# An encoder layer: the in-projection as seven block products per pair of column tiles and pair of token blocks, x transposed by the host

## What was changed

The in-projection works on pairs of column tiles and pairs of token blocks. A pair of tiles (256 columns), the two halves of the 1024 rows of `w_in` and two blocks of 512 tokens form a 2x2 by 2x2 product of blocks; it is taken as seven block products of 12 matmuls, where eight were needed. Four sums of weight blocks are made by VectorE for each step, and four sums of blocks of u once for each half of the tokens. VectorE combines the seven products into four results. The first four column tiles of the first 1024 tokens are taken plainly, while the sums of u are made; 22 steps of seven products follow, ten for the first half of the tokens and twelve for the second. The second half's blocks of u are made by VectorE and GpSimd during the first eight steps, kept in device memory, and loaded over the first half's blocks at the turn. The host lays x out transposed (beside x by rows, which is still read for the mean squares), the weights by pairs, and the gain by partitions; no transposes are left on TensorE in the front, and the inverse roots are spread over the partitions by 16 small matmuls. The convolution takes half of the tokens at a time and keeps edges from half to half. Buffers and semaphores are renamed or moved accordingly.

```diff
+PAIRS = ((0, 1), (2, 3), (4, 5), (6, 7), (8, 9), (10, 11), (16, 20), (17, 21), (12, 13), (18, 22), (19, 23), (14, 15))
+KIND = ("q", "q", "k", "k", "v", "v", "gated", "gated", "out", "gated", "gated", "out")
+PLAIN_TILES = 4
+STEP_PAIRS = (2, 3, 6, 7, 8, 9, 10, 11, 4, 5) + tuple(range(12))
+N_STEPS = len(STEP_PAIRS)
+TURN = 10
...
+        PRODUCT_BANK = (0, 1, 2, 3, 0, 2, 3)
...
+            for j in range(4):
+                sp.dma_start(row_tiles[j][:, :], x_rows[j * P:(j + 1) * P, :]).then_inc(row_loaded[j], 16)
+            sp.dma_start(u_raw[0][0][:, :, :], x_first[0, 0]).then_inc(x_loaded[0][0], 16)
+            load_pair(0)
+            sp.dma_start(u_raw[0][1][:, :, :], x_first[0, 1]).then_inc(x_loaded[0][1], 16)
...
+            def load_next(k):
+                sp.wait_ge(pair_ready, 7 * (TURN - 1) + k + 1)
+                if k == 0:
+                    sp.wait_ge(block_stored, 16 * 12)
+                    sp.wait_ge(sum_stored, 16 * 16)
+                sp.dma_start(u_slot[k][1][:, :, :].bitcast(FP32), u_dram[k]).then_inc(block_placed[k], 16)
...
+            b11, b21, b12, b22 = (u_raw[b][kh][:, :, :] for b in range(2) for kh in range(2))
+            t1, t2, t3, t4 = (u_sum[k][:, :, :] for k in (3, 1, 2, 5))
+            pool.wait_ge(u_ready, 4)
+            pool.wait_ge(sumsq_ready, 8)
+            nc.gpsimd.tensor_tensor(t1, b12, b11, ALU.subtract).then_inc(u_summed, 1)
+            pool.wait_ge(u_summed, 1)
+            nc.gpsimd.tensor_tensor(t2, b22, t1, ALU.subtract).then_inc(u_summed, 1)
+            pool.wait_ge(u_summed, 2)
+            nc.gpsimd.tensor_tensor(t4, b21, t2, ALU.subtract).then_inc(u_summed, 1)
+            nc.gpsimd.tensor_tensor(t3, b22, b12, ALU.subtract).then_inc(u_summed, 1)
+
+            def make_blocks(i):
+
+                if i == 0:
+                    pool.wait_ge(plain_ready, 8)
+                else:
+                    pool.wait_ge(sum_stored, 64 * i)
+                pool.dma_start(piece[:, :, :, :], x_second[i]).then_inc(piece_loaded, 16)
+                inverse_root(8 + 2 * i)
+                inverse_root(9 + 2 * i)
+                pool.wait_ge(u_ready, 4 + i + 1)
+                p11, p21, p12, p22 = (piece[:, b, 4 * kh:4 * kh + 4] for b in range(2) for kh in range(2))
+                at = slice(i * P, (i + 1) * P)
+                for k, block_of_u in ((0, p11), (4, p21), (6, p22)):
+                    pool.dma_start(u_dram[k][:, :, at], block_of_u).then_inc(block_stored, 16)
+                pool.wait_ge(block_stored, 48 * (i + 1))
...
+                for k, sum_of_u in ((3, p11), (2, p12), (1, p22), (5, p21)):
+                    pool.dma_start(u_dram[k][:, :, at], sum_of_u).then_inc(sum_stored, 16)
...
+            def split_pair(s, k):
+                raw = pair_raw[s % 2]
+                src = (raw[:, 0, 0:4], pair_sum[:, 1], pair_sum[:, 2], pair_sum[:, 0], raw[:, 0, 4:8], raw[:, 1, 4:8], pair_sum[:, 3])[k]
+                dve.wait_ge(pair_hi, 7 * s + k + 1)
+                nc.vector.scalar_tensor_tensor(pair_w[k][1][:, :, :], src, weight_scale(STEP_PAIRS[s]), pair_w[k][0][:, :, :].bitcast(FP32),
+                                               ALU.mult, ALU.subtract).then_inc(pair_lo, 1)
+
+            def make_u_2(s):
+                dve.wait_ge(pair_ready, 7 * s + 2)
+                dve.wait_ge(first_copied, s + 1)
+                nc.vector.tensor_tensor(u_2_f[:, :], projected[:, 1], u_2_f[:, :], ALU.add).then_inc(mixed_out, 1)
...
+            def front_step(s):
+                later = s + 1 < N_STEPS
+                if s < 8 and s % 2:
+                    mean(8 + s)
+                if s == TURN:
+                    split_next(4)
+                if later:
+                    split_pair(s + 1, 0)
+                    sum_pair(s + 1, 1)
+                make_u_2(s)
+                convolve(s)
+                if later:
+                    split_pair(s + 1, 1)
+                if s == TURN:
+                    split_next(6)
+                make_u_3(s)
+                if later:
+                    split_pair(s + 1, 2)
+                make_c_22(s)
+                if later:
+                    split_pair(s + 1, 3)
+                if s == TURN - 1:
+                    split_next(0)
+                keep_lo(s, 3, 1)
+                if s < 8 and s % 2:
+                    scale_piece(s // 2)
+                if later:
+                    split_pair(s + 1, 4)
+                keep_lo(s, 0, 2)
+                gate_out(s, 0)
+                make_c_21(s)
+                gate(s, 0)
+                gate_out(s, 2)
+                gate_out(s, 3)
+                if s < 8 and s % 2 == 0:
+                    mean(8 + s)
+                if s == TURN - 1:
+                    split_next(2)
+                if later:
+                    split_pair(s + 1, 5)
+                keep_lo(s, 2, 3)
+                make_c_12(s)
+                if later:
+                    split_pair(s + 1, 6)
+                gate(s, 1)
+                gate_out(s, 1)
+                if s + 2 < N_STEPS:
+                    sum_pair(s + 2, 0)
+                keep_lo(s, 1, 4)
...
-            def turn_u(sb, j):
-                pe.wait_ge(u_ready, 2 + 4 * sb + j + 1)
-                pe.wait_ge(u_lo_ready, 4 * sb + j + 1)
-                for kt in range(KT):
-                    last = nc.tensor.transpose(u_turned[:, j % 2, kt], u_tile[:, j % 2, kt * P:(kt + 1) * P],
-                                               identity[:, :])
-                last.then_inc(turned, 1)
...
+            def pair_product(s, k):
+                pe.wait_ge(pair_lo, 7 * s + k + 1)
...
+                if s and k == 0:
+                    if kind_of(s - 1) in ("q", "k"):
+                        pe.wait_ge(lo_ready, 4 * steps_of(s - 1, "q", "k") + 2)
+                    elif kind_of(s - 1) == "out":
+                        pe.wait_ge(gated_out, 6 * steps_of(s - 1, "out") + 1)
+                    else:
+                        pe.wait_ge(hi_ready, hi_made(s - 1) + 1)
+                if s and k in (1, 2, 3):
+                    pe.wait_ge(mixed_out, 5 * s - 5 + (U2, C21, C12)[k - 1])
+                if k == 4:
+                    pe.wait_ge(first_copied, s + 1)
+                if k in (5, 6):
+                    pe.wait_ge(mixed_out, 5 * s + (U3, C22)[k - 5])
+                for kt in range(4):
+                    for n, (w, u) in enumerate(((0, 0), (0, 1), (1, 0))):
+                        last = nc.tensor.matmul(projected[:, PRODUCT_BANK[k]], pair_w[k][w][:, kt], u_slot[k][u][:, kt],
+                                                start=(kt == 0 and n == 0 and k < 4), stop=(kt == 3 and n == 2),
+                                                skip_group_check=True)
+                last.then_inc(pair_ready, 1)
...
-            with pe.Fori(1, QKV_TRIPLES) as t:
-                for r in range(3):
-                    pe.wait_ge(w_lo_ready, 3 + 3 * t + r + 1)
-                    for sb in range(SB):
-
-                        pe.wait_ge(piece_staged, 12 * t + 4 * r + sb + (1 if r == 0 and sb < 3 else 0))
-                        product(sb, r, slice(sb * BANK, (sb + 1) * BANK))
...
+            for tile in range(PLAIN_TILES):
+                plain_product(1, tile)
+            for s in range(N_STEPS):
+                for k in range(7):
+                    pair_product(s, k)
+                    if s < 8 and s % 2 and k == 2:
+                        spread_r(8 + s - 1)
+                        spread_r(8 + s)
...
+        "x_first": halves[0].reshape(2, BANK, 2, 4, P).transpose(0, 2, 4, 3, 1),
+        "x_second": halves[1].reshape(2, 4, P, KT, P).transpose(1, 4, 0, 3, 2),
+        "norm_mix_g": np.asarray(inputs["norm_mix_g"]).reshape(KT, P).T,
+        "w_in": w_tiles[np.array(PAIRS)].transpose(0, 2, 1, 3, 4),
```

More of the change, by code:

```diff
@@ L108, in build @@
-        projected = front.enter_context(nc.psum_tensor("projected", [P, 4 * BANK], FP32))
-        u_turned = front.enter_context(nc.psum_tensor("u_turned", [P, 2, KT, P], FP32))
-        front.close()
+        u_slot = [[placed(ADDRESS[k] + 8192 * n, f"u_{'hi' if n == 0 else 'lo'}_{k}", [P, 4, BANK], F32R) for n in range(2)] for k in range(7)]
+        u_raw = [[placed(ADDRESS[k], f"u_raw_{k}", [P, 4, BANK]) for k in ks] for ks in ((1, 2), (3, 5))]
+        u_sum = {k: placed(ADDRESS[k] + 8192, f"u_sum_{k}", [P, 4, BANK]) for k in (1, 2, 3, 5)}
@@ new lines, in build, with kind_of, half_of, steps_of @@
+        front.close()
+        def kind_of(s):
+            return KIND[STEP_PAIRS[s]]
+        def half_of(s):
+            return int(s >= TURN)
+        def steps_of(s, *kinds):
+            return sum(kind_of(n) in kinds for n in range(s))
+        def hi_stores(s, i):
+            return 2 + steps_of(s, "q", "k") + (steps_of(s, "v") if i == 0 else 0)
+        def lo_stores(s, i):
+            return 2 + steps_of(s, "q", "k") + (steps_of(s, "v") if i else 0)
+        def hi_made(s):
```

(185 more changed lines are left out.)

815 lines of the change are left out of this document (433 added, 382 removed).

## The computation

```python
u = rms_norm(x, norm_mix_g)
proj = u @ w_in                                # (2048, 1024) @ (1024, 3072)
q, k, v, bg, cg, hv = split(proj)              # 512 columns each
att = diff_attention(q, k, v, lam, rel_bias)   # 4 heads, softmax twice per head
att = rms_norm(att, subln_g) * (1 - lam_init)
conv = bg * short_conv(cg * hv, conv_w)        # centred, width 3, over the tokens
x = x + concat(att, conv) @ w_out
z = rms_norm(x, norm_ffn_g)
x = x + (silu(z @ w_gate) * (z @ w_up)) @ w_down
out = rms_norm(x, final_g)
```

## The kernel as it stood

| | us |
|---|---|
| median of 3 runs | 2727.83 (2726.62 to 2729.09) |
| span of the profiled execution | 2725.8 |
| TensorE matmuls busy | 2654.9 (97%) |
| VectorE busy | 1504.7 (55%) |
| ScalarE busy | 1021.4 (37%) |
| GpSimd busy | 499.8 (18%) |
| in-projection matmuls | 2304, three lines of 300.8, 300.0 and 299.8 busy |

### Its profile

The page is one execution under the profiler, slowest core; times in us unless marked ns, Lnnn a source line. Parts: engine busy times, 40 slices in busy tenths (PEclk is TensorE's granted clock), DMA queues, the critical chain, the costliest instruction groups (busy, mean ns, idle before and its releaser), DMA issues. The chain is left out here.

```text
span 2725.8 us, 34351 instructions
## 1 busy us (share of the span) xinstructions
PE 2654.9 (97%) x12280; PEld 2176.9 (80%) x12280; DVE 1504.7 (55%) x2203; ACT 1021.4 (37%) x1429; POOL 499.8 (18%) x339
## 2 busy tenths in 40 slices
PE   7999999989999999999999999999999999999998
PEld 6788888867777777778888888878888888888887
DVE  5311122267888888854476666686656653434344
ACT  5210000046777667742243333343333322323232
POOL 1000000037777777730000000000000000000000
PEclk9999999999999999989999999999999999999999
DMA  5643111222131131046673222342222235556464
GB/s 158 165 117 99 62 39 38 62 62 54 43 81 47 39 73 43 24 143 202 219 248 116 80 92 73 111 158 89 77 84 90 76 109 169 173 178 208 143 210 124
DMA packets 260688, 298.30 MB, mean 109 GB/s; under 512 B 15200, under 2 KB 179552, under 8 KB 260608
## 3 DMA queue, kind: packets, MB, share of 16 engines
q1 hardware_dynamic: 256528, 289.33, 35.8%
q0 software_dynamic: 1728, 6.29, 0.6%
q10 hardware_dynamic: 2352, 1.64, 0.2%
HBM read 212.28 MB, written 84.93 MB: 109 GB/s over the span
## 5 line engine op out<-in xcount | busy, mean ns | idle before, releaser
L1845 PE MATMUL banks<-z_hi,w_hi 128*128 128x512 f32 x1116 | 434.5, 389 | 1.7 <-DVE u L1427 1.0
L1845 PE MATMUL banks<-z_lo,w_hi 128*128 128x512 f32 x1116 | 434.2, 389 | 0.0
L1845 PE MATMUL banks<-z_hi,w_lo 128*128 128x512 f32 x1116 | 434.2, 389 | 0.0
L1641 PE MATMUL projected<-u_t_hi,w_part_hi 128*128 128x512 f32 (+1 forms) x768 | 300.8, 392 | 2.4 <-issue 2.4
L1641 PE MATMUL projected<-u_t_hi,w_part_lo 128*128 128x512 f32 (+1 forms) x768 | 300.0, 391 | 0.0
L1641 PE MATMUL projected<-u_t_lo,w_part_hi 128*128 128x512 f32 (+1 forms) x768 | 299.8, 390 | 0.0
L727 POOL TENSOR_TENSOR exp<-exp,exp 128x2048 f32<-128x2048 f32 x64 | 295.7, 4620 | 5.3
L888 ACT ACTIVATE exp<-exp,neg_max 128x2048 f32<-128x2048 f32 x128 | 257.3, 2010 | 39.8 <-DVE neg_max L1298 38.6
L756 POOL TENSOR_TENSOR y_rstd<-y_mean,neg_half 128x1 f32<-128x1 f32 x16 | 9.7, 605 | 1305.6 <-DVE y_mean L1582 1305.6
L1845 PEld LDWEIGHTS banks<-z_hi,w_hi 128*128 128x128 f32 x1116 | 209.5, 188 | 46.4 <-issue 2.8
L1845 PEld LDWEIGHTS banks<-z_hi,w_lo 128*128 128x128 f32 x1116 | 209.5, 188 | 43.8
(11 more groups left out here) (154 smaller groups left out, 4553.0 us busy)
## 6 DMA issues: line engine op xcount, KB each, us to landing
down_raw<-in_w_down SPq DMA_DIRECT2D x88, 512.0 KB, 4.4
gate_raw<-in_w_gate SPq DMA_DIRECT2D x44, 512.0 KB, 4.7
up_raw<-in_w_up SPq DMA_DIRECT2D x44, 512.0 KB, 5.6
hidden_t<-hid_stage SPq DMA_DIRECT2D x88, 256.0 KB, 2.6
hid_raw<-hidden_t SPq DMA_DIRECT2D x88, 256.0 KB, 3.6
w_raw<-in_w_in SPq DMA_DIRECT2D x24, 512.0 KB, 5.2
projected_t<-stage SPq DMA_DIRECT2D x48, 256.0 KB, 2.6
q_part_hi<-projected_t SPq DMA_DIRECT2D x32, 256.0 KB, 4.6
```

What stands on the lines that cost most here:

```text
L1641: last = nc.tensor.matmul(projected[:, bank * BANK:(bank + 1) * BANK], w_part[w][:, r if w else HI_SLOT[r], kt], u_t[u][:, kt, rows], star ...
L1845: last = nc.tensor.matmul(c_bank[BANK_OF[k]], w_slot[k][w][:, kt], block[z][:, kt], start=(kt == 0 and t == 0 and k < 4), stop=(kt == 3 an ...
```

## On the chip

Change in run time: -1.7%.

The kernel with the change takes 2681.35 us (2678.98 to 2682.5, 4 executions), beside 2727.78 us for the kernel before on the same chip: ratio 0.9826, 95% interval 0.9814 to 0.9839, so 46 us or 1.7% faster. The forecast was 2660 us with a range of 2640 to 2690. The profile of the kernel after is of the fastest of its four executions (2678.98 us), so spans differ a little more than medians.

The account below looks back on a forecast made before the run. The prediction took TensorE to bound the front. From 2728 us it subtracted 84 us for matmuls, transposes, pauses and clock, and added 16 us for stalls, start and exchange: 2660 us, range 2640 to 2690.

Parts of the forecast that it names:

- 264 matmuls fewer at 226 ns each are 60 us: In-projection: 2304 matmuls become 2040, 264 fewer at 226 ns, saving 60 us, all on the path.
- The 128 transposes are 16 us of real time: Front, TensorE: the 128 transposes of u go; busy 23 us with overlap, 16 us taken as their real share.
- the pauses and the low clock around them: Front: pauses and lower granted clock around the transposes (0.93 over the first 100 us) go, saving about 8 us.
- 8 us by VectorE's load in the steps: In-projection steps: VectorE at 75 to 100% beside TensorE's 19.0 us per step, taken as 8 us of stalls.
- 8 us for the start and the exchange of blocks: Start sums on GpSimd behind the second block's arrival, and exchanging seven blocks (7 MB) between the halves, cost some 8 us.
- The stalls come from the number of VectorE's operations: In-projection steps: VectorE does at least 20 operations of 0.69 us, 13.8 us, in a step of q or k.
- GpSimd's sums take 4.6 us each, by its products in attention: At the start, GpSimd makes four sums of 128x2048, 4.6 us each, judged by its attention products.
- A step in which VectorE also scales a piece of the second half's u overruns TensorE's 19 us: A step multiplying by b takes VectorE 17 us, 20 us with the piece scaled in it, against TensorE's 19.0 us.
- The strongest way to slower: In-order waits make VectorE take 23.5 us per step; 22 steps lose 4.5 us each, about 2743 us; slower: 3%.

## Afterwards

### Why the prediction was right, and which term was off

The kernel became faster by 46 us, from 2727.8 to 2681.4 us, because TensorE sets the time of the front and got less to do there: 264 product matmuls fewer and no transposes. From the first in-projection matmul to the first score matmul it took 549.3 us before and 500.4 us after. The forecast was 68 us, 2660 us; the measured time lies inside its range of 2640 to 2690, which took in a miss of 21 us. Its points one by one:

1. *264 matmuls fewer at 226 ns each are 60 us.* Right. Where nothing waits the rate is the same after the change: 796 matmuls in 180 us. The 2304 matmuls made 521 us of the 549, and the 2040 make 462 of the 500.

2. *The 128 transposes are 16 us of real time, and the pauses and the low clock around them another 8 us.* Right. The front before had 549.3 - 521.3 = 28.0 us beyond its product matmuls. By the starts of TensorE's instructions, 15.5 us of it went into the transposes behind the first product, 4.5 us into two pauses, and 3.2 us into 15 product matmuls about 0.43 us apart instead of 0.226 us. Small matmuls for the bias (2.8 us before, 1.9 us after) stay, and those that spread the inverse roots add 2.3 us.

3. *Stalls that the change brings: 8 us by VectorE's load in the steps, and 8 us for the start and the exchange of blocks.* The second of these is the term that was mis-sized. The front after has 500.4 - 461.5 = 38.9 us beyond its product matmuls. Within the steps TensorE waited for 3.5 + 1.4 + 1.4 = 6.3 us, near the forecast. At the start and at the turn, where the second half's blocks of u replace the first half's, it waited for 0.9 + 6.9 + 3.2 + 4.7 = 15.7 us. The clock added to that: behind the waits of 6.9, 3.2 and 4.7 us it issued 10, 13 and 8 matmuls about 0.43 us apart, which is the level of 1.2 GHz, instead of 0.226 us at 2.4 GHz, 6.5 us in all. So about 22 us stand against the 8. The granted clock was 0.83 of full speed from 280 to 300 us, 0.91 from 300 to 320 us and 1.00 from 320 us on. The Trainium skill, "TensorE: Matmul & The Clock Gate", Part 1, describes two levels of the clock, set by how busy the engine has been; the trace agrees, as the slow matmuls stand right behind the waits. Not every such wait does this: behind the one of 3.5 us at 139 us the clock stayed at full speed in this execution.

4. *The stalls come from the number of VectorE's operations.* Only in part right, and this is the main finding. The prediction counted operations at 0.69 us each and let GpSimd work beside them for nothing. In fact **each long GpSimd operation that reads SBUF held a VectorE operation with two SBUF inputs until it was through**: at the start a split took 5.74 us instead of 2.29 and three sums of weight blocks took 4.5, 5.0 and 5.1 us instead of 0.69, and at the turn splits took 4.96, 6.08 and 5.10 us instead of 0.69, 2.29 and 0.69. TensorE's waits of 6.9, 3.2 and 4.7 us follow them. With GpSimd's four sums of blocks of u given to VectorE the kernel took 2671.6 us, with its three splits of blocks of u at the turn given to VectorE 2675.6 us, though VectorE had 9.2 and 6.9 us more to do (the sums were also ready 7.4 us earlier, so a part of the first gain can be that). The waits of 6.9 and 3.2 us fell to 1.8 us and to nothing; that of 4.7 us only to 4.2 us, with three more splits ahead of it on VectorE, so of that one the hold's share is not shown. With 24 added GpSimd subtractions in a stretch where TensorE had not waited, VectorE was busy for 32.5 us more without any more work, TensorE issued 27 matmuls fewer there, and the kernel took 2687.5 us; with 24 memsets in their place it took 2679.1 us, as if nothing had been added. The Trainium skill, "SBUF — State Buffer", "Who interferes with whom", has this rule: a VectorE instruction with two SBUF inputs contends with a GpSimd instruction that reads SBUF, not with one that only writes it. The runs agree on the reads and on the writes. VectorE's operations with an input in PSUM kept their 0.68 us beside GpSimd's reads.

5. *GpSimd's sums take 4.6 us each, by its products in attention.* For the operation itself this was right. They took 6.6, 6.5, 5.0 and 5.1 us, because the hold is mutual: each started while VectorE was in an operation with two SBUF inputs and ended about 4.47 us behind the end of that one. What the row of attention could not show is what GpSimd costs the others, as VectorE's input there comes from PSUM. In the kernel before, at 705.07 us, VectorE took 0.69 us for a split from PSUM inside a GpSimd product that ran from 704.77 us for 4.62 us.

6. *A step in which VectorE also scales a piece of the second half's u overruns TensorE's 19 us.* The trace does not bear this out. The two waits of 1.4 us, at 177 and 217 us, come one step later, and between the scaling and the wait VectorE had stood waiting for TensorE (at 161 and 201 us), so it had caught up; and the step that both multiplies by b and scales a piece, from 223 us, has no wait. Behind those pauses of VectorE, four of its operations took 1.7 to 1.8 us instead of 0.69 us beside GpSimd's short sums of the pieces, 4.3 us more in all, and three passes of the convolution follow. That this hold makes these waits is argued from the trace, not tested. The wait of 3.5 us at 139 us had another cause: ScalarE stood for 7 us at the square of a row of x that landed late, with the high parts of the next weights queued behind it. With the square placed behind them the wait was gone and the kernel took 2675.0 us.

The strongest way to slower that the prediction named, VectorE at 23.5 us in every step, did not come: in the second half step follows step every 19.0 us.

With the three repairs together (the sums and the splits on VectorE, the square later) the kernel took 2659.8 us. So GpSimd's long operations and the late row account for 21.6 us of the time after the change. That this is the forecast's 2660 us is chance: the forecast was for the kernel without them. What is left of the waits is 8.7 us. Two of 1.4 us are those behind GpSimd's short sums; the longest, 4.1 us, lies at the turn, where seven splits of 2.29 us fall into a step and a half and VectorE works from 264 to 290 us without a pause. That this one is VectorE's load, as the prediction had it, is argued from the trace and was not tested alone.

### What to carry to other kernels

When a change gives GpSimd work beside a nearly full VectorE, look at where VectorE's operands lie: with two inputs in SBUF, a long GpSimd operation that reads SBUF costs VectorE its own remaining length. Here it paid to let VectorE do the work at 2.29 us instead of GpSimd at 4.5 us alone and 5.0 to 6.6 us beside VectorE. In a profile this shows as VectorE busy at 100% with few instructions; compare the mean duration of one form in two windows before counting operations. And in an in-order queue, put an operation that waits for a transfer behind those that the critical engine needs.

### What the hardware showed that was not expected

The hold has a size that can be read from ends. A held VectorE operation of 0.69 us ended 0.55 us behind the end of the GpSimd operation, and a held one of 2.29 us ended 2.15 us behind it, so it had stood for all of it and then run. The other way round, all seven long GpSimd subtractions of the front ended 4.46 to 4.50 us behind the end of the VectorE operation in which they had started: the engines take turns, and the one that comes second waits for the whole of the other's instruction.

Many short holds cost less than their sum: 24 GpSimd operations of 2.5 us held VectorE for 32.5 us in all, 1.4 us each, since each holds only from the moment at which VectorE comes to an operation with two SBUF inputs. Two inputs in SBUF are not the only form that counts: two of these 24 started inside a VectorE multiplication of 128x1025 by a scalar per partition (L1445, one input in SBUF, 0.76 us) and ended 2.24 us behind it, 2.74 us after they had started, where those with no VectorE operation ahead took 2.4 us.
